# Two decoder blocks in one kernel: the mixers' branch gates computed by seven quarter products

### What is the reference?

```python
def mixer_block(h, ...):
    proj = (h @ w_in).astype(jnp.float32)          # w_in: 1024 x 8208
    (..., gate_a, gate_b, gate_c) = split_columns(proj)   # each 512 x 1024
    ...                                            # y_a, y_b, y_c: each 512 x 512
    merged = (jax.nn.sigmoid(gate_a) * (y_a @ w_branch_a)
              + jax.nn.sigmoid(gate_b) * (y_b @ w_branch_b)
              + jax.nn.sigmoid(gate_c) * (y_c @ w_branch_c))
    return merged @ w_out

for layer in range(2):
    h = rms_norm(x, norm_mix_pre[layer])
    x = x + rms_norm(mixer_block(h, ...), norm_mix_post[layer])
    h = rms_norm(x, norm_ffn_pre[layer])
    x = x + rms_norm(swiglu(h, ...), norm_ffn_post[layer])
```

### What was edited?

Two gate tiles of one branch form a set, and one stage (`t`, 6 to a layer) works on two sets. Features, outputs and tokens are each halved, and seven products of 4 feature tiles by 256 tokens replace eight. After the seven gate blocks of a stage come two blocks of 1024 columns with its four branch products. The four mixed activation operands are made during the head from `x`, which is scaled in place; one goes over a part of `u_hi`/`u_lo`. The space of `x` then takes weight pieces and weight sums (`xr`). `x` is loaded again behind the gates, from the input in layer 0, from the output tensor in layer 1, to which it is stored at that layer's start. Merged values stay in float32 (`mg_f`) and are split in the last stage. The loops over gates are unrolled.

```diff
+GATE_ST = 6
+GATE_BLOCKS = 9
+N_GATES = GATE_ST * GATE_BLOCKS
+GATE_OUTS = 4 * GATE_ST
...
+        x_at = top[0]
         x = place("x", [P, KD, T])
+        xr = place("xr", [P, 4, BLK], F32, x_at)
...
-        mg_hi = region("mg_hi", [P, KD, T], 48, F32R)
-        mg_lo = region("mg_lo", [P, KD, T], 64, F32R)
+        mg_f = region("mg_f", [P, KD, T], 48)
+        mg_lo = region("mg_lo", [P, KD, T], 48, F32R)
+        mg_hi = region("mg_hi", [P, KD, T], 64, F32R)
+        gm = region("gm", [P, 3, 2, KD // 2, T // 2], 64, F32R)
...
+        def gate_piece(bl, li, t, i):
+
+            if i == A21:
+                return raw[:, bl.raw(1), :], raw_in[bl.raw(1)], 16 * (bl.raw_uses(1) + t) + 16
+            b = (t + {A11: 0, A12: 1, A22: 2}[i]) % 3
+            if b == 0:
+                return raw[:, bl.raw(0), :], raw_in[bl.raw(0)], 16 * (bl.raw_uses(0) + t) + 16
+            return xr[:, 0 if b == 1 else 3, :], gate_extra_in[b - 1], 16 * (li * GATE_ST + t) + 16
+
+        def branch_piece(li, t, s):
+            return xr[:, 1, :], branch_in, 16 * (2 * (li * GATE_ST + t) + s) + 16
+
+        gate_p, gate_s = xr[:, 2, :], sum_s[:, :]
...
+        def gate_mixed(c, part):
+
+            if c == G_N1:
+                return (u_hi, u_lo)[part][:, 0:KH, RIGHT]
+            return gm[:, c - 1, part, :, :]
+
+        def gate_moving(i, k):
+
+            if i in (0, 3, 5):
+                tile, cols = {0: (k, LEFT), 3: (KH + k, LEFT), 5: (KH + k, RIGHT)}[i]
+                return u_hi[:, tile, cols], u_lo[:, tile, cols]
+            c = {1: G_N1, 2: G_Z, 4: G_T3, 6: G_T4}[i]
+            return gate_mixed(c, 0)[:, k, :], gate_mixed(c, 1)[:, k, :]
...
+        def gate_set(t, s):
+
+            return divmod(2 * t + s, 3)
...
+                    if li > 0 and i == RING:
+                        sp.wait_ge(x_ready.sem, x_ready.upto(2 * li, 2 * KD))
+                        sp.dma_start(dram["out"], x[:, :, :]).then_inc(spilled, 16)
...
+                sp.wait_ge(lo_split, b.n(0) + 1)
+                piece(0, A11)
+                sp.wait_ge(lo_split, b.n(1) + 1)
+                piece(0, A21)
+                sp.wait_ge(mix_lo.sem, mix_lo.upto(li, 3))
+                piece(0, A22)
+                sp.wait_ge(mix_lo.sem, mix_lo.upto(li, 4))
+                piece(0, A12)
...
+                    if i == 3:
+                        sp.wait_ge(lo_split, b.n(-1) + (RAW + 1))
+                        sp.dma_start(x[:, :, :], dram["x" if li == 0 else "out"]).then_inc(x_back, 16)
...
-                with pe.Fori(0, GATE_TURNS) as j:
-                    b, o = turn(bl.on(N_HEAD), ou.on(N_HEAD), j, N_GATE, N_GATE)
-                    for i in range(N_GATE // 2):
-                        pe_block(pe, b, 2 * i, o, 2 * i, u_hi, u_lo)
-
-                        pe.wait_ge(y_lo.sem, y_lo.upto(li, 12 if i % 3 == 2 else 8))
-                        y = ((ya_hi, ya_lo), (yc_hi, yc_lo), (yb_hi, yb_lo))[i % 3]
-                        pe_block(pe, b, 2 * i + 1, o, 2 * i + 1, y[0], y[1], kn=4)
-                b, o = bl.on(N_HEAD + N_GATE * GATE_TURNS), ou.on(N_HEAD + N_GATE * GATE_TURNS)
+                bg, og = bl.on(N_HEAD), ou
+                for t in range(GATE_ST):
+                    o = gate_outs(og, t)
+                    for i in range(GATE_BLOCKS):
+                        p = t * GATE_BLOCKS + i
+                        slot = bg.slot(p)
+                        pe.wait_ge(lo_split, bg.n(p) + (RAW + 1))
+                        if i >= O_FIRST:
+                            st = i - O_FIRST
+                            _, branch = gate_set(t, st)
+                            y_hi_t, y_lo_t = ((ya_hi, ya_lo), (yc_hi, yc_lo), (yb_hi, yb_lo))[branch]
+                            pe.wait_ge(y_lo.sem, y_lo.upto(li, (4, 8, 12)[branch]))
+                            for tile in range(2):
+                                n = 2 * st + tile
+                                if t > 0:
+                                    pe.wait_ge(branch_free[n].sem, branch_free[n].upto(li, t))
+                                else:
+                                    src = side((f"s{HEADS - 1}0", f"s{HEADS - 1}1", "var7", "out7")[n], li)
+                                    pe.wait_ge(src.drained, src.n + 2)
+                                for k in range(KH):
+                                    w = slice(tile * W_HALF + k * P, tile * W_HALF + (k + 1) * P)
+                                    mm = three(ps[4 + n][:, :], w_hi[:, slot, w], w_lo[:, slot, w], y_hi_t[:, k, :], y_lo_t[:, k, :],
+                                               k == 0, k == KH - 1)
+                                mm.then_inc(branch_half.sem if tile == 0 else block_done, 1)
+                            continue
+                        if t == 0 and i == 1:
+                            pe.wait_ge(mix_lo.sem, mix_lo.upto(li, 4))
+                        of = DEST[i]
+                        if i in (0, 1):
+                            pe.wait_ge(drained[o.bank(of)], o.uses(of) + 1)
+                        elif i in (2, 4, 6):
+                            pe.wait_ge(gate_fork.sem, gate_fork.upto(li, 4 * t + {2: 1, 4: 3, 6: 4}[i]))
+                        for st in range(2):
+                            to = ps[o.bank(of)][:, token_half(st)]
+                            for k in range(KH):
+                                w = slice(st * W_HALF + k * P, st * W_HALF + (k + 1) * P)
+                                mv_hi, mv_lo = gate_moving(i, k)
+                                first = i < 2 and st == 0 and k == 0
+                                mm = three(to, w_hi[:, slot, w], w_lo[:, slot, w], mv_hi, mv_lo, first, k == KH - 1, i >= 2 or st == 1)
+                        mm.then_inc(block_done, 1)
...
+                def mixed_high(c):
+
+                    n = MIX_ORDER.index(c)
+                    act.wait_ge(mix_sum.sem, mix_sum.upto(li, 4))
+                    if c == G_N1:
+                        act.wait_ge(block_done, bl.n(N_HEAD - 1) + (RING + 1))
+                    of = {G_N1: x[:, 0:KH, LEFT], G_T3: x[:, 0:KH, RIGHT], G_T4: x[:, KH:KD, LEFT], G_Z: x[:, KH:KD, RIGHT]}[c]
+                    nc.scalar.activation(gate_mixed(c, 0), of, ACT.Copy, scale=-1.0 if c == G_Z else 1.0).then_inc(mix_hi.sem, 1)
...
-                with act.Fori(0, GATE_TURNS) as j:
-                    b, o = turn(bl.on(N_HEAD), ou.on(N_HEAD), j, N_GATE, N_GATE)
-                    for i in range(N_GATE // 2):
-                        act_split(act, b, 2 * i + AHEAD)
-                        act.wait_ge(drained[o.bank(2 * i)], o.uses(2 * i) + 2)
-                        nc.scalar.activation(gt[i % 2][:, :], gt[i % 2][:, :], ACT.Sigmoid).then_inc(sig.sem, 1)
-                        act_split(act, b, 2 * i + 1 + AHEAD)
-                        if i % 3 == 2:
-                            m = i // 3
-                            act.wait_ge(mac_add.sem, mac_add.upto(li, j * 4 + (2 * m + 2)))
-                            act.wait_ge(consts_in, CONSTS)
-                            nc.scalar.activation(mg_hi[:, one(j * 2 + m), :], flat(mac[m]), ACT.Copy).then_inc(mg_hi_ev.sem, 1)
...
+                def merged_high(k):
+
+                    mp, last = k // 2, GATE_ST - 1
+                    n = 3 * mp + 2
+                    act.wait_ge(merged.sem, merged.upto(li, merged_upto(n // 2, n % 2, k % 2)))
+                    done(last, 2 if k < 4 else 4)
+                    nc.scalar.activation(mg_hi[:, k, :], mg_f[:, k, :], ACT.Copy).then_inc(mg_hi_ev.sem, 1)
...
+                for t in range(GATE_ST):
+                    first, end = t == 0, t == GATE_ST - 1
+                    gate_high(t, 3)
+                    if first:
+                        y_high(4, li)
+                    done(t, 0)
+                    empty(t, OUT_B)
+                    nc.scalar.activation(gate_bank(t, OUT_B), gate_bank(t, OUT_A), ACT.Copy).then_inc(gate_fork.sem, 1)
+                    if first:
+                        y_high(5, li)
+                    gate_high(t, 4)
+                    done(t, 1)
+                    nc.scalar.activation(S[4][:, :], gate_bank(t, OUT_D), ACT.Copy).then_inc(gate_fork.sem, 1)
+                    if first:
+                        y_high(6, li)
+                    gate_high(t, 5)
+                    done(t, 2)
+                    nc.scalar.activation(acc[:, :], gate_bank(t, OUT_B), ACT.Copy).then_inc(gate_fork.sem, 1)
+                    if first:
+                        y_high(7, li)
+                    gate_high(t, 6)
...
+                    gate_high(t, 7)
+                    done(t, 4)
+                    empty(t, OUT_C)
+                    nc.scalar.activation(gate_bank(t, OUT_C), gate_bank(t, OUT_B), ACT.Copy).then_inc(gate_fork.sem, 1)
...
+                    gate_high(t, 8)
+                    gate_high(t, 9)
+                    act.wait_ge(gate_right.sem, gate_right.upto(li, t + 1))
```

(269 more changed lines are left out.)

96 lines of the change are left out of this document (82 added, 14 removed).

### Where does the old version spend its time?

How to read it: one execution, slowest core, us unless ns; L and a number is a source line. 1 busy time by engine, 2 the same in 40 slices (tenths; PEclk the granted TensorE clock), 3 DMA queues, 4 the chain that set the end, 5 groups by cost and what they waited for, 6 DMA issues and landing times.

```text
span 2699.4 us, 40708 instructions
## 1 busy us (share of the span) xinstructions
PE 2686.2 (100%) x16180; PEld 2365.8 (88%) x16180; DVE 1815.3 (67%) x2603; ACT 1293.7 (48%) x1942; POOL 57.0 (2%) x59
## 2 busy tenths in 40 slices
PE   9999999999999999999999999999999999999998
PEld 7887888899988888788889998999988877899987
DVE  6944655588854784555568884588854798688843
ACT  5334533455542533643455563365542457555631
POOL 0030000000000003000000000000000000000000
PEclk9999999999999999999999999999999999999999
DMA  4241233233332224133323333233332330233332
GB/s 149 79 128 64 90 97 102 82 118 102 101 101 89 86 79 133 51 98 101 101 84 110 113 93 99 82 117 102 97 105 88 117 114 2 71 118 108 95 102 80
DMA packets 80219, 259.63 MB, mean 96 GB/s; under 512 B 9936, under 2 KB 12368, under 8 KB 79536
## 3 DMA queue, kind: packets, MB, share of 16 engines
q1 hardware_dynamic: 74160, 248.57, 29.3%
q10 hardware_dynamic: 5888, 8.68, 1.2%
HBM read 247.51 MB, written 2.10 MB: 92 GB/s over the span
## 4 chain that ended last, share of the span: by engine, by line
PE 98%; DVE 1%; ACT 1%; issue 0%; ACTq 0%; POOL 0%; DVEq 0%; POOLq 0%
PE bank L484 30%; PE bank L485 30%; PE bank L486 30%; PE bank L1878 1%; PE bank L1856 1%; PE bank L1637 1%; PE bank L1842 1%; PE bank L1653 1%; PE bank L1684 1%; PE bank L1774 0%; PE bank L1665 0%; PE bank L551 0%; PE bank L559 0%; DVE x L836 0%; PE bank L1668 0%
## 5 line engine op out<-in xcount | busy, mean ns | idle before, releaser
L484 PE MATMUL bank<-u_hi,w_hi 128*128 128x512 f32 (+1 forms) x2352 | 799.5, 340 | 0.9 <-DVE w_lo L670 0.9
L485 PE MATMUL bank<-u_lo,w_hi 128*128 128x512 f32 (+1 forms) x2352 | 790.1, 336 | 0.0
L486 PE MATMUL bank<-u_hi,w_lo 128*128 128x512 f32 (+1 forms) x2352 | 789.8, 336 | 0.0
L670 DVE TENSOR_TENSOR w_lo<-raw,w_hi 128x1024 fp32r<-128x1024 f32 x346 | 426.6, 1235 | 450.2 <-ACT w_hi L666 448.4
L666 ACT ACTIVATE w_hi<-raw 128x1024 fp32r<-128x1024 f32 x346 | 364.2, 1054 | 335.8 <-PE bank L486 283.5
L484 PEld LDWEIGHTS bank<-u_hi,w_hi 128*128 128x128 f32 x2352 | 446.6, 190 | 51.9 <-DVE w_lo L670 3.2
L485 PEld LDWEIGHTS bank<-u_lo,w_hi 128*128 128x128 f32 x2352 | 446.6, 190 | 47.2 <-issue 2.4
L486 PEld LDWEIGHTS bank<-u_hi,w_lo 128*128 128x128 f32 x2352 | 446.5, 190 | 46.1
L484 PE MATMUL bank<-cm,w_hi 128*128 128x256 f32 x1152 | 326.0, 283 | 0.0
L485 PE MATMUL bank<-cm,w_hi 128*128 128x256 f32 x1152 | 326.0, 283 | 0.0
L486 PE MATMUL bank<-cm,w_lo 128*128 128x256 f32 x1152 | 326.0, 283 | 0.0
(11 more groups left out here) (319 smaller groups left out, 3602.2 us busy)
## 6 DMA issues: line engine op xcount, KB each, us to landing
raw<-in_weights SPq DMA_DIRECT2D x338, 512.0 KB, 3.4
rx<-in_weights SPq DMA_DIRECT2D x72, 512.0 KB, 3.4
raw<-in_weights SPq DMA_DIRECT2D x48, 256.0 KB, 2.7
raw<-in_weights SPq DMA_DIRECT2D x32, 384.0 KB, 3.0
rot_s<-rot_in ACTq DMA_DIRECT2D x32, 128.0 KB, 2.3
q_s<-q_in ACTq DMA_DIRECT2D x52, 64.0 KB, 2.9
x<-in_x SPq DMA_DIRECT2D x4, 512.0 KB, 6.5
ret_mask<-in_ret_mask SPq DMA_DIRECT2D x2, 1024.0 KB, 6.3
```

Source lines behind the costliest of these rows:

```text
L484: nc.tensor.matmul(out, st_hi, mv_hi, start=first, stop=False, skip_group_check=onto)
L485: nc.tensor.matmul(out, st_hi, mv_lo, start=False, stop=False, skip_group_check=onto)
L486: return nc.tensor.matmul(out, st_lo, mv_hi, start=False, stop=last, skip_group_check=onto)
L670: nc.vector.tensor_tensor(w_lo[:, bl.slot(p), :], raw[:, bl.raw(p), :], w_hi[:, bl.slot(p), :].bitcast(F32), ALU.subtract).then_inc(lo_spl ...
```

### How fast was the old version?

| | |
|---|---|
| profiled execution / its span | 2701.17 us / 2699.4 us |
| TensorE (PE) busy | 2686.2 us, 100%; granted clock 0.999 |
| VectorE (DVE) busy | 1815.3 us, 67% |
| ScalarE (ACT) busy | 1293.7 us, 48% |
| chain that ended last | PE 98%, DVE 1%, ACT 1% |
| weight load of 512 KB | 3.4 us from issue to landing |
| ScalarE copy of a weight block (L666) | 1054 ns; by L1002 1062 ns |
| gates and branches of layer 0 | 281 to 477 us |

### What did the forecast say?

TensorE was taken to bound the kernel where the change acts, so time is passes times pitch. 2701.6 us less 19.2 saved plus 2 of pause gave 2684.4; it predicted 2684.5 us, range 2680.5 to 2693.

### Did it help?

Change in run time: -0.18%.

The changed kernel takes 2696.26 us (median, 2695.8 to 2698.99) against 2701.56 us for the kernel before, measured beside it. The ratio is 0.9982, with an interval of 0.9974 to 0.999. The sign of the forecast holds; the time lies above its range of 2680.5 to 2693.

A forecast was written before the change was run, and what follows sets the result against it.

The forecast's parts named there:

- The sign of the forecast: Whole kernel: faster than before, with a chance of 0.93 for faster by over 0.2%.
- The gain on TensorE: Gate stages: 168 passes of 256 columns replace 96 of 512, saving 1.6 us a stage, 19 us in all.
- VectorE's load: Gate stages: VectorE's work, 24.6 us of about 31 us a stage (79%), stays off the critical path.
- The opposite case: All 12 stages: VectorE's in-order chain makes TensorE wait about 2 us each, giving 2708 us; slower by over 0.2%: 0.03.
- the allowance of 1 us of pause: Start of each mixer's gates: TensorE pauses 1 us a layer, 2 us in all, for operand and fourth weight piece.
- the sum: Whole kernel: 2701.6 us less 19.2 saved plus 2 of pause gives 2684.4 us.
- three blocks of cover: Start of gates: three blocks of 2.9 us cover the fourth weight piece's load (3.4 us) and splits (1.06, 1.22 us).
- Spill and reload of `x`: Around the gates: storing and reloading x runs under matmuls with blocks of slack.

### Why the prediction had the sign and missed the size

- **The gain on TensorE was right.** The gates are made in 12 stages, 6 in each of the two mixers; a stage makes four gate tiles and their four branch products. A 256-column pass costs 120 ns and a 512-column pass 227 ns; 168 of the one for 96 of the other save 1.6 us a stage, 19.3 us in 12 stages. From the second stage of each layer on, a stage is 31.06 us with no pause. The Trainium skill's page "TensorE: Matmul & The Clock Gate" (Back-to-back issue gap) gives 2.5 ns plus N/2.4 for the isolated gap, 109.2 and 215.8 ns; an estimate of the saving by it is 28.5 us. The traces show 120 and 227 ns, and the measurement decides.
- **VectorE's load was right.** For a stage 79% was forecast, and 23.93 of 31.06 us (77%) were measured from the second stage on. The opposite case, that this load makes TensorE wait about 2 us in every stage, did not occur: no such wait is in these stages.
- **The step that failed is the allowance of 1 us of pause at the start of each mixer's gates.** The first stages of the two mixers were 5.94 and 6.06 us longer than a later one. In layer 0 that is 3.05 us in which TensorE waits for the last mixed operand, 1.45 us in which it waits for ScalarE's bank copy ahead of the third gate block, and 1.4 us for passes at the lower clock in between, which at full clock would have been a longer wait for the same copy. The main cause is the order of the queues of ScalarE and VectorE there. With the same work in another order, the operand and the bank copy both moved ahead, the first stages were 31.72 and 31.58 us in place of 37.00 and 37.12, and the kernel took 2685.4 in place of 2696.26 us; the forecast was 2684.5 us.
- **Why the allowance was too small.** The place was named, and also that the operand waits for the last head block, but the sum had only the load and the split of the fourth weight piece in it, and no time for making the operand or for its place in the queues. Alone its 1.04 and 1.22 us would fit under the first gate block's 2.9 us. In these traces ScalarE and VectorE do their work in the order of the program: the operand stood behind a silu that waited for VectorE and behind a weight split, and began 2.5 us after the head block had released it. And "three blocks of cover" for the fourth weight piece overlooked that the bank copy for the third block is queued behind that piece's split: it had two blocks of cover. Moving the operand alone gave 2691.43 us, moving the copy alone 2692.63 us, 4.8 and 3.6 us less, both together 10.9 us less. So both orders counted, and each hides part of the other.
- **The clock was not in the sum.** After such a pause passes start 0.21 us apart for about 3 us, at a granted clock of 0.51 in the changed kernel. What this costs depends on what stands behind it. With only the operand moved ahead it cost 1.6 us in layer 0 (layer 1 had the same pause and no fall). In the changed kernel it cost 0.2 us at most in layer 0, since the bank copy came late anyway: when the first pause was filled with unused passes, the second block ran at full clock, the third began only 0.17 us sooner, the fall moved behind the next wait and the kernel became 3.4 us slower, 2699.65 us. The Trainium skill's page "TensorE: Matmul & The Clock Gate" (HAM oscillation — how this bites in real kernels) puts the penalty at the throttled time times one half. The 1.6 us for 3.4 us at a granted clock of 0.54 agree; the changed kernel does not, because a later wait hides it.
- **A second miss, smaller:** scaling `x` in place puts ScalarE operations of 0.71 us into the head, and TensorE waits 0.65 us for `sq_lo` (made by VectorE for the norm of a head) once in each layer where it had not: 1.3 us. In layer 0 one of them stands ahead of a weight split, and `sq_lo` behind that split starts at 185.43 in place of 184.69 us. That the scaling causes the wait is read from this order, not tried.
- **Spill and reload of `x` cost nothing visible**, as forecast: no wait of TensorE names them.

The account: 19.3 us saved, 12.0 lost in two first stages, 1.3 in the heads, leaves 6.0; the spans differ by 5.2. Of the rest, 0.3 us is a later first pass at the program's start (9.18 against 8.88 us), and 0.5 us is open.

### What carries over to other kernels?

This kernel, whose matmul engine had hardly a pause, lost most at the seams, where a new form begins. For such a place write down the in-order queue of each engine there, with the time at which each entry is released, and not only the chain of data. Whatever waits for a late load should stand behind everything that is already due. Filling a pause with unused work kept the clock up at that place, but a slow stretch in front of another wait can be free, and here the fall came back behind the next pause.

### What was not expected of the hardware?

The time varies from run to run where the clock can fall. Kernels with idle pauses of 2.5 to 3 us spread over 3.2 us (the changed one), 4.2 us (only the operand moved ahead) and 3.3 us (only the bank copy moved ahead); the one without them spreads over 0.5 us (2685.19 to 2685.67, four runs). With only the copy moved, the granted clock of a run goes with its time: 0.999 at 2691.18 us, 0.998 in three runs of 2691.95 to 2692.96 us, 0.997 at 2694.1 and 2694.48 us. The clock is not all of it: with the copy moved and the pause filled, all six runs have 0.999 and still spread over 1.6 us. With the operand moved, two equal pauses in one execution had the fall behind one and not behind the other, and with only the copy moved 27 passes in a row were slow in layer 1 against 15 in layer 0.
